# Decode attention over paged latents: value products from rounded parts and rests, key pages in two sets of places, latent pages issued by GpSimd

**Profile.** How to read it: one execution, slowest core, us unless ns; L and a number is a source line. 1 busy time by engine, 2 the same in 40 slices (tenths; PEclk the granted TensorE clock), 3 DMA queues, 4 the chain that set the end, 5 groups by cost and what they waited for, 6 DMA issues and landing times. The chain is left out here.

```text
span 2125.9 us, 41977 instructions
## 1 busy us (share of the span) xinstructions
PE 2018.2 (95%) x16176; PEld 1866.3 (88%) x16176; DVE 1271.4 (60%) x1888; ACT 774.2 (36%) x1164; POOL 219.1 (10%) x101
## 2 busy tenths in 40 slices
PE   6789999999999999999979999999999989989995
PEld 5579999999999999999979999999888865559995
DVE  2687777777777777897769620223443342239776
ACT  3143333333333333454445432223444331115543
POOL 0100000000000000000004333333122200000001
PEclk9999999999999999999989999999999999999997
DMA  9955556555655555735464222235222348853447
GB/s 367 403 185 194 194 201 207 206 183 203 211 202 191 207 186 190 278 109 161 129 251 172 75 70 90 100 119 164 80 69 69 99 149 253 255 168 110 132 151 222
DMA packets 133473, 372.27 MB, mean 175 GB/s; under 512 B 13379, under 2 KB 40899, under 8 KB 131075
## 3 DMA queue, kind: packets, MB, share of 16 engines
q1 hardware_dynamic: 132226, 368.59, 51.2%
q0 software_dynamic: 1152, 2.36, 0.6%
HBM read 343.11 MB, written 27.79 MB: 174 GB/s over the span
## 5 line engine op out<-in xcount | busy, mean ns | idle before, releaser
L680 POOL TENSOR_TENSOR w_lo<-w_raw,w_hi 128x1024 fp32r<-128x1024 f32 (+1 forms) x89 | 211.8, 2381 | 1715.8 <-ACT w_hi L1287 1715.8
L1343 ACT ACTIVATE w_hi<-w_raw 128x1024 fp32r<-128x1024 f32 x180 | 190.4, 1058 | 339.3 <-PE ps L788 185.4
L1813 DVE TENSOR_TENSOR w_lo<-w_raw,w_hi 128x1024 fp32r<-128x1024 f32 x186 | 227.8, 1225 | 125.9 <-ACT w_hi L1343 118.2
L784 PE MATMUL ps<-operand_hi,w_hi 128*128 128x288 f32 x1080 | 290.0, 295 | 0.0
L784 PE MATMUL ps<-operand_lo,w_hi 128*128 128x288 f32 x1080 | 289.7, 294 | 0.0
L784 PE MATMUL ps<-t_hi,w_hi 128*128 128x288 f32 x992 | 272.7, 301 | 4.9 <-DVE c_v L1955 2.8
L784 PE MATMUL ps<-t_lo,w_hi 128*128 128x288 f32 x992 | 267.5, 296 | 0.0
L784 PEld LDWEIGHTS ps<-operand_hi,w_hi 128*128 128x128 f32 x1080 | 202.7, 188 | 0.1
L784 PEld LDWEIGHTS ps<-operand_lo,w_hi 128*128 128x128 f32 x1080 | 202.7, 188 | 0.0
L784 PEld LDWEIGHTS ps<-t_hi,w_hi 128*128 128x128 f32 x992 | 187.2, 189 | 14.5 <-issue 11.2
L1287 ACT ACTIVATE w_hi<-w_raw 128x1024 fp32r<-128x1024 f32 (+1 forms) x91 | 92.7, 1019 | 289.7 <-PE ps L725 186.4
(11 more groups left out here) (326 smaller groups left out, 3847.8 us busy)
## 6 DMA issues: line engine op xcount, KB each, us to landing
w_raw<-wstream SPq DMA_DIRECT2D x177, 512.0 KB, 3.4
ada_ring<-adastream SPq DMA_DIRECT2D x114, 512.0 KB, 4.4
a<-wstream SPq DMA_DIRECT2D x90, 512.0 KB, 4.8
s<-wstream SPq DMA_DIRECT2D x45, 512.0 KB, 3.4
ada_first_ring<-adastream SPq DMA_DIRECT2D x36, 512.0 KB, 9.7
ada_third<-adastream SPq DMA_DIRECT2D x32, 512.0 KB, 6.4
page_t<-pages SPq DMA_DIRECT2D x48, 330.0 KB, 3.5
x_residual<-x_in SPq DMA_DIRECT2D x8, 1152.0 KB, 9.8
```

The source lines that it names most:

```text
L680: pool.tensor_tensor(WL[:, n.slot, 0:width], WR[:, n.slot, 0:width], WH[:, n.slot, 0:width].bitcast(F32), ALU.subtract).then_inc(w_lo_read ...
L784: pe.matmul(PS[:, bank, 0:HALF], WH[:, c.slot, k * P:(k + 1) * P], x(k), start=(first and k == 0 and x is hi), stop=False, skip_group_chec ...
L1343: act.activation(WH[:, c.slot, :], raw, ACT.Copy).then_inc(w_hi_ready, 1)
L1813: dve.tensor_tensor(WL[:, c.slot, :], raw, WH[:, c.slot, :].bitcast(F32), ALU.subtract).then_inc(w_lo_ready, 1)
```

**Old kernel.**

| what | before |
|---|---|
| time, median of 3 runs | 2125.8 us (2125.77 to 2126.38) |
| the profiled execution: time / span | 2127.86 / 2125.9 us |
| mean granted clock of TensorE | 0.982 |
| busy: PE, DVE, ACT, POOL | 95%, 60%, 36%, 10% of the span |
| sample stage, first score record to last value record | 1732.4 to 1889.8 us |

**Reference program.**

```python
def sample_latent_attention(q_lat, q_pe, ckv_new, kpe_new, cache_ckv, cache_kpe, page_table):
    past_ckv = cache_ckv[page_table].reshape(bd, -1, KV_LORA_RANK)
    past_kpe = cache_kpe[page_table].reshape(bd, -1, QK_ROPE_DIM)
    s_past = (jnp.einsum('bqhc,bkc->bhqk', q_lat, past_ckv)
              + jnp.einsum('bqhr,bkr->bhqk', q_pe, past_kpe)).astype(jnp.float32) * SOFTMAX_SCALE
    s_new = (jnp.einsum('bqhc,bkc->bhqk', q_lat, ckv_new)
             + jnp.einsum('bqhr,bkr->bhqk', q_pe, kpe_new)).astype(jnp.float32) * SOFTMAX_SCALE
    s_new = jnp.where(causal, s_new, -jnp.inf)
    p = jax.nn.softmax(jnp.concatenate([s_past, s_new], axis=-1), axis=-1).astype(ckv_new.dtype)
    return (jnp.einsum('bhqk,bkc->bqhc', p[..., :n_past], past_ckv)
            + jnp.einsum('bhqk,bkc->bqhc', p[..., n_past:], ckv_new))
```

**Patch.**

- The latents and the probabilities of a request are each split into a rounded part (fp32r) and a rest, and a page's values become three products: part by part, rest of the probabilities by part, part by rest of the latents. The same for the new latents.
- ScalarE rounds the eight latent pages of a request into eight places of their own (`latents_high`), after the request's probabilities; VectorE subtracts, in place, in two halves with the copies of the new keys between them (`latents_low`). TensorE waits page by page for `nat_split`.
- ScalarE evacuates all the rounded probabilities in one instruction; VectorE subtracts them from the same banks after it.
- The key pages have two sets of places, used by turns. Their landing is waited for once for the six first pages and once for the two last.
- GpSimd issues the latent pages, the sync engine the key pages alone. GpSimd's last two subtractions of rests of weights come after that.
- Several tiles lie elsewhere. Left out of the diff below: two semaphores of an earlier stage are replaced by a pair that was there.

```diff
@@ -157,7 +157,6 @@
         KHH = at("k_rope_hi", xo + 1280, [P, TP], F32R)
         KL0 = at("k_rope_lo", xo + 1792, [P, TP], F32R)
         KTH = at("k_nope_hi", xo + 2304, [P, G * TP], F32R)
-        CKVS = at("latent_sample", xo + 4352, [P, CT, TS])
         QNH = at("q_latent_hi", xo + 4608, [P, CT * T], F32R)
         QNL = at("q_latent_lo", xo + 6912, [P, CT * T], F32R)
         NAT_ODD = at("page_latent_odd", xo, [P, NPG, R])
@@ -184,10 +183,9 @@
         QPS = at("q_rope_sample", po + 12544, [ROPE, NB, H, NS])
         PGA = at("page_t", po, [P, 6, PGT])
         OLS = at("sample_out_latent", po + 4096, [P, R])
-        CKN = at("new_latent", po + 4608, [TS, R])
+        CKN = [at(f"new_latent_{n}", po + 4608 + i * R, [TS, R], F32R) for i, n in enumerate(("hi", "lo"))]
         NAT = at("page_latent", po + 5760, [P, NPG, R])
-        PTS = at("probs_t_sample", po + 9856, [P, NPG * P])
-        PTN = at("probs_t_new", po + 10880, [TS, P])
+        NAT_LO = [at("page_latent_lo", po + 5760, [P, NPG, R], F32R), at("page_latent_odd_lo", xo, [P, NPG, R], F32R)]
         QS = at("q_batch", po + 11008, [P, CT * P + P])
         WV = at("wv_ring", xo + 4608, [P, G, CT * VD])
         ao = place(4 * CH)
@@ -199,10 +197,13 @@
         CKV = at("latent", ao + 2 * T, [P, CT * T])
         QNLO = at("q_nope_lo", ao + 2 * T, [P, G, T], F32R)
         KPE = at("k_rope", ao + 2 * T + CT * T, [P, T])
+        PGA_ODD = [at("page_t_odd0", ao, [P, 3, PGT]), at("page_t_odd1", xo + 4608 + 2 * PGT, [P, 3, PGT])]
+        PGB_ODD = at("page_t_end_odd", ao + 3 * PGT + 4, [P, 2, PGT])
         mo = place(96 * NM)
         MOD = at("mod", mo, [P, 96, NM])
         so = place(SMALL)
         SM = at("small", so, [P, SMALL])
+        CKVS = at("latent_sample", so + _C["state"][0], [P, CT, TS])
         QNS = at("q_nope_sample", so + _C["c"][0], [P, G, P])
         AT = at("mod_scale", place(KT * NM), [P, KT, NM])
         CST = at("conv_state", place(KT * 18), [P, KT * 18])
@@ -211,6 +212,8 @@
         RC = at("rstd_columns", place(16), [P, 16])
         PTB = at("page_ids", place(NB * NPG), [1, NB * NPG], I32)
         ro = place(T)
+        PTS = [at(f"probs_t_sample_{n}", o, [P, NPG * P], F32R) for n, o in (("hi", po + 9856), ("lo", ro))]
+        PTN = [at(f"probs_t_new_{n}", o, [TS, P], F32R) for n, o in (("hi", po + 10880), ("lo", ro + NPG * P))]
         R0 = at("rstd0", ro, [P, T])
         uo = place(TP + 8 + NB * (NS + 2))
         UP = at("u_prompt", uo, [P, TP + 2])
@@ -218,6 +221,9 @@
         R1 = at("rstd1", uo, [P, T])
         WK.append(at("wk3", mo, [P, CT * P]))
         to = place(3 * T)
+        HI_AT = (xo + 4612 + 5 * PGT, xo + 4612 + 5 * PGT + R, xo + 4096, po + 11648, po + 13568, mo,
+                 so + _C["c"][0], to + PAST + TS + 8)
+        NAT_HI = [at(f"page_latent_hi{j}", o, [P, R], F32R) for j, o in enumerate(HI_AT)]
         T1 = at("tmp1", to, [P, T])
         T2 = at("tmp2", to + T, [P, T])
         ACC = at("acc", to + 2 * T, [P, T])
...
@@ -356,7 +362,8 @@
         qlat_done, qlat_evac = sem("qlat_done"), sem("qlat_evac")
         score_done, bias_ready, exp_done, p_ready = sem("score_done"), sem("bias_ready"), sem("exp_done"), sem("p_ready")
         tr_done, pt_evac, pv_done, o_done = (sem(n) for n in ("tr_done", "pt_evac", "pv_done", "o_done"))
-        pgt_landed, nat_landed = [sem(f"pgt_landed{i}") for i in range(3)], [sem(f"nat_landed{i}") for i in range(2)]
+        nat_hi, nat_split = sem("nat_hi"), sem("nat_split")
+        pgt_landed, end_landed, nat_landed = ([sem(f"{n}_landed{i}") for i in range(2)] for n in ("pgt", "end", "nat"))
         sq_ready, sqk_done, new_done, new_evac = sem("sq_ready"), sem("sqk_done"), sem("new_done"), sem("new_evac")
         s_bias, s_exp, s_norm = sem("s_bias"), sem("s_exp"), sem("s_norm")
         str_done, spt_v, spt_a, spv_done, ols_ready, olt_done, olt_evac = (
@@ -371,6 +378,15 @@
 
         block = ctx.enter_context(nc.Block())
 
+
+        def load_pages(eng, b, dst, lo, hi, landed, used, per=0):
+
+            for j in range(NPG):
+                page = dst(j)
+                pid = eng.value_load(PTB[0:1, bass.ds(b * NPG + j, 1)], min_val=0, max_val=POOL_PAGES - 1)
+                if j % 3 == 0 and used is not None and (j == 0 or per):
+                    eng.wait_ge(used[0], used[1] + j // 3 * per)
+                eng.dma_start(page, pages[bass.ds(pid, 1), :, lo:hi].rearrange("a p n -> p (a n)")).then_inc(landed[j // 6 % len(landed)], 16)
 
         @block.sync
         def _(sp):
@@ -588,20 +604,14 @@
             for j in range(G):
                 load_wk(j, j)
 
-            def load_pages(b, dst, lo, hi, landed, used, per=0):
-
-                for j in range(NPG):
-                    page = dst(j)
-                    pid = sp.value_load(PTB[0:1, bass.ds(b * NPG + j, 1)], min_val=0, max_val=POOL_PAGES - 1)
-                    if j % 3 == 0 and used is not None and (j == 0 or per):
-                        sp.wait_ge(used[0], used[1] + j // 3 * per)
-                    sp.dma_start(page, pages[bass.ds(pid, 1), :, lo:hi].rearrange("a p n -> p (a n)")).then_inc(landed[j // 3 % len(landed)], 16)
-
-            def load_keys(b, used=None):
-                load_pages(b, lambda j: PGA[:, j, :] if j < 6 else PGB[:, j - 6, :], 0, PGT, pgt_landed, used, 1)
-
-            def load_latents(b, odd, used=None):
-                load_pages(b, lambda j: (NAT_ODD if odd else NAT)[:, j, :], PGT, PGW, nat_landed[odd:odd + 1], used)
+            def load_keys(b, odd, used=None):
+
+                def place_of(j):
+                    if j >= 6:
+                        return (PGB_ODD if odd else PGB)[:, j - 6, :]
+                    return PGA_ODD[j // 3][:, j % 3, :] if odd else PGA[:, j, :]
+
+                load_pages(sp, b, place_of, 0, PGT, (pgt_landed[odd], end_landed[odd]), used, 1)
 
             def group_loads(g, n, last):
                 for k in range(6):
@@ -610,7 +620,7 @@
 
                     sp.wait_ge(tables_landed, 48)
                     sp.wait_ge(w_used, W_OUT)
-                    load_keys(0)
+                    load_keys(0, 0)
                 else:
                     sp.wait_ge(score_done, g * 16 + 16)
                     sp.wait_ge(rope_parked[1], 128)
@@ -623,14 +633,10 @@
                 group_loads(g, Chunk(W_GRP + 2, 6, g), False)
             group_loads(H // G - 1, Chunk(W_GRP + 2 + 6 * (H // G - 1)), True)
             sp.wait_ge(qlat_done, H)
-            load_latents(0, 0)
-            load_keys(1, (sqk_done, 1))
-            sp.wait_ge(pv_done, H + BEGUN)
-            load_latents(1, 1)
+            load_keys(1, 1)
             with sp.Fori(0, NB // 2 - 1) as i:
                 for odd in range(2):
-                    load_keys(i * 2 + (2 + odd), (sqk_done, i * 6 + (4 + 3 * odd)))
-                    load_latents(i * 2 + (2 + odd), odd, (spv_done, i * 2 + (1 + odd)))
+                    load_keys(i * 2 + (2 + odd), odd, (sqk_done, i * 6 + (1 + 3 * odd)))
 
             def load_wv(h, s):
                 sp.dma_start(WV[:, s, :], wv_in[bass.ds(h, 1), :, :].rearrange("a p n -> p (a n)")).then_inc(wv_landed[s], 16)
@@ -685,10 +691,24 @@
                 rest(Chunk(1, 2, i), CH2)
             pool.wait_ge(w_lo_ready, W_KV + 2)
             assert (W_PAIR2 - W_KV) % 2
-            with pool.Fori(0, (W_PAIR2 - W_KV) // 2 - 1) as i:
+            with pool.Fori(0, (W_PAIR2 - W_KV) // 2 - 2) as i:
                 rest(Chunk(W_KV + 2, 2, i))
                 rest(Chunk(W_KV + 3, 2, i))
-            rest(Chunk(W_PAIR2 - 1))
+            rest(Chunk(W_OUT + 1))
+
+            def load_latents(b, odd, used=None):
+                load_pages(pool, b, lambda j: (NAT_ODD if odd else NAT)[:, j, :], PGT, PGW, nat_landed[odd:odd + 1], used)
+
+            pool.wait_ge(tables_landed, 48)
+            pool.wait_ge(qlat_done, H)
+            load_latents(0, 0)
+            pool.wait_ge(pv_done, H + BEGUN)
+            load_latents(1, 1)
+            with pool.Fori(0, NB // 2 - 1) as i:
+                for odd in range(2):
+                    load_latents(i * 2 + (2 + odd), odd, (spv_done, i * 2 + (1 + odd)))
+            rest(Chunk(W_OUT + 2))
+            rest(Chunk(W_OUT + 3))
 
 
             pool.wait_ge(x_parked, 16)
...
...
@@ -1188,22 +1208,22 @@
                     last = pe.transpose(PS[0:TS, 7, k * P:(k + 1) * P], CKVS[:, k, :], ident)
                 last.then_inc(new_done, 1)
 
-            def sample_scores(b):
+            def sample_scores(b, odd, turns):
                 pe.wait_ge(sq_ready, b * 2 + 1)
 
                 def triple(c, k, rows):
                     return (PS[:, c, 0:3 * P].rearrange("p (a n) -> p a n", a=3), QS[rows, k * P:(k + 1) * P],
-                            PGA[rows, 3 * c:3 * c + 3, k * PGC:k * PGC + PAGE])
+                            (PGA_ODD[c] if odd else PGA[:, 3 * c:3 * c + 3, :])[rows, :, k * PGC:k * PGC + PAGE])
 
                 def single(c, k, rows):
```

(115 more changed lines are left out.)

**Estimate beforehand.** TensorE was taken as the bound, the sync engine's queue just behind. Eight times 2.1 is 17 us, less 3.5 in the last batch, plus 2 to 3 for late key pages: about 15 us, so 2111 us, between 2103 and 2121.

**Effect.** The edit hardly moved the run time (-0.21%).

| what | before | changed |
|---|---|---|
| time, median of 15 runs each | 2126.8 us (2122.2 to 2132.0) | 2122.9 us (2117.8 to 2126.9) |
| ratio to before, 95% interval | | 0.9979 (0.9970 to 0.9988) |
| profiled execution: time / span | 2127.9 / 2125.9 us | 2123.1 / 2121.4 us |
| mean granted clock of TensorE | 0.982 | 0.978 |

A forecast was written before the change was run, and what follows sets the result against it.

The forecast's parts named there:

- The price of the three products, 2.05 us saved a request: Value products in the sample stage: 27 records at 0.227 us, 6.1 us in place of 8.2, saving 2.1 in each of eight batches.
- TensorE sets the turn and the sync engine's queue stands just behind it: Sample stage: TensorE takes 18.1 us a batch almost without gap; the queue's sixteen page issues take 16.4 to 17 us.
- ScalarE's and VectorE's new work under the scores: Sample stage, per batch: roundings 4.8 us, subtractions 5.5, probabilities' rests 1.3; mostly hidden, VectorE held about 13 of 16 us.
- bound of 15.5 us a turn: DMA in the sample stage: at 256 GB/s it can't go below about 15.5 us a batch, so it just fits.
- The way to a slower kernel that was named: Sample stage: slow GpSimd issues or delayed new keys' columns raise the period to 19 us, 2134 us total; chance of slower 0.07.
- What comes back at the last request, 3 to 4 us: Last batch: nothing hides rounding, the rests and the first page, so 3 to 4 us of the gain are lost.
- The late key pages, 2 to 3 us: Sample stage: two sets of places for key pages remove waits for late ones, a gain of some 2 to 3 us.

**Why the prediction was wrong: the stage gained less per turn than forecast, and the rest of the kernel gave more than half of the gain back.**

The direction was right, the size was not: 2111 us in a range of 2103 to 2121 was forecast, 2122.9 us (ratio 0.9979, 0.9970 to 0.9988) came out.

**The main cause.** Value products that cost TensorE less make the kernel faster, and less than forecast. The gain is TensorE's: values and new latents of a request fell from 8.12 to 6.67 us, which takes the turn of the stage from 18.1 to 16.7 us. Over the six turns between the first request's values and the seventh's that is 8.7 us (109.1 with plain values on the same queues and places, 100.4 in the changed kernel); with 3.5 us of waits for late key pages, which the profile before has and another execution of the same stage had not, 12.2 us in the profiles. It takes both parts of the change: with the split values and two sets of key places but all pages issued by the sync engine the six turns took 111.2 us; with the places and the second queue but plain values they took 109.1, and that kernel's time was 2126.1 us (ratio 0.9994, 0.9984 to 1.0005), so without the three products nothing clear of noise is left. Of the 12.2 us, 7.8 went again outside these turns, which leaves the 4.5 us by which the two spans differ. The largest pieces are 3.3 us more from the start of the kernel to the first scores, 3.0 us at the end of the kernel, 1.3 us between the value weights and the last vector instruction, and 1.05 us at the last request.

**The price of the three products, 2.05 us saved a request: mis-sized.** This is the step that failed. It took 27 products at 0.227 us, 6.1 us, against 8.2. Measured were 6.67 against 8.12, so 1.45 saved. The products come at 0.2325 us, and at four places a request, where products of 128 rows and of 64 rows follow each other, at 0.31 to 0.34, which makes up 0.4 us of the difference. Over eight requests the mis-sizing is about 5 us, the largest error of the sum. The Trainium skill (FP8 and Floating Point Precision, TensorE Precision Notes) says that true float takes four passes through the array; the trace comes near it, with two records of 0.429 us, 0.86 us, for a plain product of 512 columns and 0.2325 for a rounded one, a ratio of 3.7.

**TensorE sets the turn and the sync engine's queue stands just behind it: right in kind, the queue under-priced.** The step took eight issues as the 8.2 us of their group in the timeline and sixteen as 16.4 to 17. From the first issue for one request to the first for the next the queue needs 18.65 to 18.9 us in the profile before, so it is slower than TensorE's 18.1 to 18.3, not faster, and lives on a lead that it loses at about 0.5 us a turn. With the latents put back on the sync engine and the split values kept, the turns took 18.5 us in the mean and the kernel 2129.6 us (ratio 1.0010, 0.9997 to 1.0023): a gain of TensorE alone is lost. The Trainium skill (DMA: Bandwidth & Descriptors, Issuing engine by pattern) names the sync engine for simple loads. Here GpSimd's issues came 1.24 us apart, no faster than the sync engine's 1.17, and the split was still worth 10.8 us in six turns, as sixteen issues in one queue (18.7 us) do not fit into 16.7.

**ScalarE's and VectorE's new work under the scores: right.** Rounding took 0.53 us a page, subtracting 0.62, and TensorE had no gap in the turns. VectorE was busy for 10.5 us of a turn, less than the 13 that were said, which changes nothing in the sum. DMA, whose bound of 15.5 us a turn was said to just fit, worked at 0.87 to 0.90 of the time in turns of 16.7 us. The way to a slower kernel that was named, GpSimd's pace or the new keys' columns, did not show.

**What comes back at the last request, 3 to 4 us: right in kind, about right in size.** 4.2 us stand bare between the last transposes and the last values, so that the gap between the values of the last two requests grew from 2.8 to 5.3 us, and a stretch of 3.4 us at the lower clock fell into those values (7.19 us for the 24 products in place of 5.77). The stretch from the seventh request's values to the value weights grew by 1.05 us although two requests' values in it are 1.45 us shorter each, so 4 us came back. With plain values for that request alone the wait fell by 1.6 us and the products rose by as much; the time stayed (2123.2 us).

**The late key pages, 2 to 3 us: right in the trace, not fixed.** The profile before has 3.5 us of them, but in an execution of a kernel with the same sample stage, whose queue was 1.8 us further ahead, there were none (six turns in 109.1 us). How much of the 3.5 us the median holds is open.

**The end of the kernel: not in the sum.** The prediction looked at GpSimd's issues only for their pace. GpSimd closes the kernel with a drain, which took 7.55 us with 8 transfers issued and 10.84 with 72. Before, it ended 0.3 us ahead of the sync engine's last wait; now it ends 2.2 us behind it and sets the end. The traces of three more kernels show it: 64 transfers of 4 bytes added to the kernel before made the drain 9.75 us and moved the end from 6.9 to 8.8 us after the last vector instruction (ratio 1.0010, 1.0000 to 1.0019); a drain put into GpSimd's idle time brought the last one to 7.09 us and the end to 6.7; and without the last drain the changed kernel ended 6.5 us after the last vector instruction. In the tails of the traces it costs 1.7 to 3 us. The times are less clear: 2119.9 us without the drain (ratio 0.9969, 0.9960 to 0.9979), but 2122.6 with the early one (0.9977, 0.9966 to 0.9988), against 2122.9.

**The start of the kernel: not in the sum, and its cause is open.** 0.8 us of the 3.3 are the rest of the new latents, which stands between their transposes and the first scores (2.15 us from one to the other before, 2.97 after). Most of the rest, 2.2 us, is there at 160 us already, far ahead of all that the change does, and 1.3 us of it at 28 us, before the first stretch at the lower clock (at 35.3 us before and 37.8 after):

```profile
27.25 1.08 PE L757 MATMUL ps<-ada_ring,small 128*32 128x128 f32 x32 [0.90 <-issue]
28.58 1.08 PE L777 MATMUL ps<-ada_ring,small 128*32 128x128 f32 x32 [0.90 <-issue]
```

The granted clock was at its lower level in the first 150 us for 20 us in both profiles whose kernels have the sample stage of before, and for 27 to 39 us in all six whose kernels derive from the changed one. These rows are the two stretches, before and changed; the column behind POOL's is the granted clock:

```profile
0.00:150.00 150.00, 110.95 (x1492) 89.90 (x1496) 88.93 (x148) 46.94 (x62) 12.11 (x12) 0.93 0.85 328
```

```profile
0.00:150.00 150.00, 112.88 (x1464) 92.22 (x1464) 85.85 (x142) 46.59 (x61) 12.14 (x13) 0.91 0.84 324
```

Eight profiles, one for each kernel, bear the difference out, but no experiment says what in the build makes it, and chance is not excluded.

The mean granted clock of every run is on record, and over many runs it sorts the kernels otherwise. It is 0.9794 in 31 runs of the kernel before (0.9800 in 21 others), 0.9795 with the small transfers added and 0.9794 in the changed kernel with plain values; it is 0.9775 in the changed kernel and 0.9766 to 0.9778 in the four others with split values. So the lower clock goes with the split values, not with the places or with GpSimd's queue. As an estimate from the two levels, 0.9794 of 2127 us is 88 us at the lower one and 0.9775 of 2121 us is 95 us; the 7 to 8 us more cost 4 us at most, if TensorE had full work in all of them. Where they lie in the mean of the runs is not shown. In the profiles one stretch of 3.4 us or more falls at the last request (from 1871.7 to 1880.7 us on) in all five kernels with split values, and in none of the three with plain ones.

A stretch at the lower clock at 1945.9 us (3.4 us long, and with it most of the 1.3 us between the value weights and the last vector instruction) comes behind a wait of TensorE that the kernel before has too, is missing in both kernels with the stage of before and is there in five of the six others. Nothing was tried on it.

**What to carry to other kernels.**

A stage saves what its bounding engine saves per turn, so take the time of a product in its new form from the same shapes, with the changes of shape between them, and multiply the error by the turns. The pace of a queue is the distance from one request's first issue to the next one's, not the length of a group of issues, and a part that is hidden by 0.5 us a turn comes out as soon as the other gets shorter. Then look at the end of the kernel: an engine that is given transfers to issue may also get a longer closing drain, which is free until it outlasts the last store. In the traces it could be paid earlier in idle time, or left out where another engine waits for every transfer; only leaving it out showed in the time as well.

**What the runs showed of the hardware that was not expected.**

- GpSimd's closing drain took 7.1 to 7.6 us with 8 transfers issued since the last drain and 9.5 to 10.8 us with 72, whether 64 of these moved 4 bytes or 256 KB each, and though the 64 had been issued 150 us earlier or more. A drain clears that: one at 1920.6 us, behind 64 transfers, took 7.78 us, and the last one after it, behind 8, took 7.09. As 64 alone took hardly longer than 8, the length is not a fixed time for each transfer.
- An issue of a page whose number is read from a table costs the sync engine's queue 1.17 us in the mean (1.09 to 1.25 inside a group of issues), 18.7 us for sixteen, though the records of the issues themselves are 0.33 us long.
- The granted clock fell to its lower level after some waits of TensorE of a few microseconds and not after others, and the place moved between kernels that had the same instructions up to there: the first 150 us had between 20 and 39 us of it. Over 10 to 31 runs of each kernel the mean granted clock was 0.9794 to 0.9800 with plain values and 0.9766 to 0.9778 with split ones.
